# A gain multiplied onto head outputs in PSUM, and a weight chunk split at another place and time

## The diff under test

The product with g_gla is applied to the head outputs in PSUM, as two products of 128x256 ahead of the computation of the roots, after the squares have been taken; the product of the opened gate with g_gla is gone. The hi part of chunk C_WQ + 1 goes to place ("H", 2), which the first output chunk had, in place of the place it shared with C_WQ. Its hi copy on ScalarE and its lo part on GpSimd move from the expert stage to the end of the mixer stage.

```diff
--- before.py
+++ after.py
@@ -118,6 +118,7 @@
     gate = ((("H", 0), t[5]), (("H", 1), ("L", 0)), (("H", 2), own_span), (t[3], ("L", 1)))
     places.update({C_OUT + i: at for i, at in enumerate(out)})
     places.update({C_WQ + h: (raw[h], t[4] if h in range(2, PH, 2) else t[1]) for h in range(PH)})
+    places[C_WQ + 1] = raw[1], ("H", 2)
     places[C_PLE] = t[2], ("L", 2)
     places.update({C_GATE + i: at for i, at in enumerate(gate)})
     return places
@@ -482,7 +483,7 @@
                 pool.wait_ge(m["xb_hi"], i + 1)
                 G.tensor_tensor(x_before[t][1], x_before_raw[t], x_before[t][0].bitcast(F32), ALU.subtract)\
                     .then_inc(m["xb_lo"], 1)
-            for n in W.ON_POOL[:-2]:
+            for n in W.ON_POOL[:-1]:
                 W.lo(pool, n)
 
         def scalar(act):
@@ -653,6 +654,7 @@
             W.hi(act, C_OUT + 3)
             cat_hi(1)
             W.hi(act, C_WQ)
+            W.hi(act, C_WQ + 1)
             for c in range(NC_):
                 act.wait_ge(m["x_turned"], c + 1)
                 A(hT[0][:, 2 * c:2 * c + 2, :], columns(x_turned(ps, c)), ACT.Copy).then_inc(m["hT_hi"], 1)
@@ -839,6 +841,10 @@
             def heads_roots():
 
                 dve.wait_ge(m["o_summed"], GH)
+
+                for j in range(2):
+                    heads = ps[:, 4 + j, 0:CW].rearrange("p (c d) -> p c d", c=GP)
+                    TT(heads, heads, g_gla.rearrange("p (c j d) -> p c j d", c=GP, j=2)[:, :, j, :], ALU.mult)
                 steps(TS(o_v[:], o_v[:], 1.0 / GDV, EPS, ALU.mult, ALU.add))
                 steps(inverse_root(nc, steps, o_v[:], o_y[:], o_t[:], o_h[:]))
 
@@ -881,7 +887,6 @@
             cat_lo(0)
             heads_roots()
             dve.wait_ge(m["opened"], 1)
-            steps(TT(opened, opened, g_gla, ALU.mult))
             open_heads()
             cat_lo(1)
             dve.wait_ge(m["peer_in"], 16)
@@ -1307,7 +1312,6 @@
             nc.gpsimd.iota(iota_i[:], pattern=[[1, TOPK]], base=0, channel_multiplier=0).then_inc(m["iota"], 1)
             pool.wait_ge(m["iota"], 1)
             nc.gpsimd.tensor_copy(iota[:], iota_i[:]).then_inc(m["iota"], 1)
-            W.lo(pool, C_WQ + 1)
             for i in range(SLOTS):
                 if i % HALF == 0:
                     pool.wait_ge(m["expert_ready"], i // HALF + 1)
@@ -1360,7 +1364,6 @@
 
             query(0)
             score(0)
-            W.hi(act, C_WQ + 1)
             softmax(0)
             query(1)
             score(1)
```

## The computation

```python
oa = rms_norm(oa, g_gla_out[i]).reshape(...) * jax.nn.silu(ra)     # GLA heads, 4 of width 128
x = x + jnp.concatenate([oa, ob], axis=-1) @ w_out[i]
# peer(rms_norm(x, g_peer)): 8 heads, 16 experts each, out of 16384
qr = (hf @ w_q).reshape(t, PEER_HEADS, 2, PEER_HALF)
sc = jnp.einsum('thcd,hcnd->thcn', qr, sub_keys)
s_top, i_top = lax.top_k(sc, PEER_TOPK)
best, pos = lax.top_k(all sums of two s_top, PEER_TOPK)            # 16 experts of each head
ub = jnp.take(u_table, ib, axis=0);  a = jnp.einsum('td,thkd->thk', xb, ub)
act = gelu(a) * softmax(best)
vb = jnp.take(v_table, ib, axis=0);  x = x + jnp.einsum('thk,thkd->td', act, vb)
```

## The kernel as it stood

| what | value |
|---|---|
| runs | 703.69, 726.27, 726.24 us (median 726.24) |
| profiled execution, slowest core | 700.4 us (cores 684.5 to 700.4) |
| mean granted TensorE clock, by core | 0.933 to 0.953 |
| TensorE / VectorE / ScalarE / GpSimd busy | 541.4 / 411.3 / 295.7 / 247.2 us |
| gathers (DMA queue 0) | 134.23 MB, 57.0% of 16 engines' span |
| chain that ended last | TensorE 39%, DMA 36% (gathers alone 32%), VectorE 14%, ScalarE 6% |
| hi copy of a chunk (L186) | 1.906 us mean |
| lo part of a chunk on VectorE (L191) | 2.570 us mean |

### Its profile

One profiled execution on the slowest core, in us unless ns is written; L12 is line 12 of the kernel. 1 busy time (PEld: TensorE's weight loads), 2 busy tenths in 40 slices (PEclk: granted clock), 3 DMA queues, 4 the chain that ended last, 5 costly groups with the idle time before them and its releaser, 6 DMA issues.

```text
span 700.4 us, 7079 instructions; the slowest of 8 cores (684.5 to 700.4 us)
## 1 busy us (share of the span) xinstructions
PE 541.4 (77%) x2420; PEld 356.7 (51%) x2420; DVE 411.3 (59%) x872; ACT 295.7 (42%) x633; POOL 247.2 (35%) x176
## 2 busy tenths in 40 slices
PE   3898989999999856776775875975866857867565
PEld 3897889988889743332331432422422422422145
DVE  3957468543533466755746747647638647653357
ACT  5730645243225443344353533534434443543343
POOL 2997032032005823423333333432533335334211
PEclk9999999699999985899999998998999989989988
DMA  8842253141069876999999999999999999999980
GB/s 226 292 129 59 73 163 98 61 121 61 1 205 321 271 234 224 322 327 345 333 337 337 324 344 342 333 334 318 341 335 332 342 326 330 331 346 327 342 286 30
DMA packets 33206, 178.62 MB, mean 255 GB/s; under 512 B 3713, under 2 KB 10258, under 8 KB 13074
## 3 DMA queue, kind: packets, MB, share of 16 engines
q0 software_dynamic: 18432, 134.23, 57.0%
q1 hardware_dynamic: 14738, 43.94, 20.2%
HBM read 177.24 MB, written 0.52 MB: 254 GB/s over the span
## 4 chain that ended last, share of the span: by engine, by line
PE 39%; DMA 36%; DVE 14%; ACT 6%; issue 3%; POOL 0%; SPq 0%; DVEq 0%; ACTq 0%
DMA x_rows<-in_experts,x_expert 32%; PE ps L1593 10%; PE ps L916 8%; DVE x_rows L1488 4%; PE ps L925 4%; PE ps L1110 2%; PE ps L1643 2%; DMA big_raw<-in_xT 2%; PE ps L1098 2%; PE ps L1206 1%; DMA m_late_raw<-in_w_chunks 1%; PE ps L1064 1%; PE ps L1076 1%; ACT x_diag L1359 1%; DVE big L191 1%
## 5 line engine op out<-in xcount | busy, mean ns | idle before, releaser
L1593 PE MATMUL ps<-x_rows,x_diag 128*128 128x512 f32 x508 | 267.2, 655 | 109.8 <-ACT x_diag L1359 109.4
L1488 DVE CUSTOM_DVE_ANT_0 x_rows<-x_rows,xg 128x1024 f32<-128x1024 f32 x128 | 156.1, 1225 | 147.1 <-DMA x_rows<-in_experts,x_expert 146.5
L1317 POOL DMA_INDIRECT x_rows<-in_experts,x_expert x128 | 143.6, 1122 | 255.0 <-PE ps L1593 245.3
L1593 PEld LDWEIGHTS ps<-x_rows,x_diag 128*128 128x128 f32 x508 | 94.7, 205 | 237.3 <-ACT x_diag L1359 162.1
L1350 ACT ACTIVATE x_acts<-x_dots,s_norm 128x1 f32<-128x1 f32 x128 | 37.6, 294 | 221.7 <-DVE x_dots L1488 220.8
L916 PE MATMUL ps<-w_H,big 128*128 128x256 f32 x320 | 65.6, 300 | 0.0
L1565 PE MATMUL ps<-big,hT 128*128 128x256 f32 x168 | 55.1, 430 | 7.2 <-POOL big L191 7.0
L916 PEld LDWEIGHTS ps<-w_H,big 128*128 128x128 f32 x320 | 54.7, 206 | 0.7 <-issue 0.6
L1359 ACT ACTIVATE x_diag<-s_ident,x_weight 128x128 f32<-128x128 f32 x127 | 51.0, 401 | 4.2
L916 PE MATMUL ps<-w_L,big 128*128 128x256 f32 x160 | 47.4, 296 | 0.0
L1565 PEld LDWEIGHTS ps<-big,hT 128*128 128x128 f32 x168 | 30.5, 218 | 26.8 <-issue 19.7
(11 more groups left out here) (291 smaller groups left out, 845.1 us busy)
## 6 DMA issues: line engine op xcount, KB each, us to landing
w_L_raw<-in_w_chunks SPq DMA_DIRECT2D x13, 1024.0 KB, 7.7
big_raw<-in_w_chunks SPq DMA_DIRECT2D x8, 1024.0 KB, 10.8
big_raw<-in_xT SPq DMA_DIRECT2D x8, 512.0 KB, 12.5
big_raw<-in_x_before SPq DMA_DIRECT2D x6, 512.0 KB, 4.2
w_H_raw<-in_w_chunks SPq DMA_DIRECT2D x3, 1024.0 KB, 9.4
m_late_raw<-in_w_chunks SPq DMA_DIRECT2D x2, 1024.0 KB, 10.1
x_rows<-in_experts,x_expert POOLq DMA_INDIRECT x128, 13.6
m_k_raw<-in_w_chunks SPq DMA_DIRECT2D x1, 1024.0 KB, 10.5
```

What stands on the lines that cost most here:

```text
L1317: nc.gpsimd.indirect_dma_start(rows[i % RING][:], None, a["experts"], bass.IndirectOffsetOnAxis(ap=expert[:, i:i + 1], axis=0))\
L1488: V.tensor_tensor_reduce(out=u, in0=u, in1=xg[:], scale=1.0, scalar=0.0, op0=ALU.mult, op1=ALU.add, accum_out=dots[:, i:i + 1]).then_inc(m ...
L1593: last = mm(ps[:, 4 + half, :], diag[i % DIAG][:], rows[i % RING][:, D + half * BANK:D + (half + 1) * BANK], start=(i == 0), stop=(i == LA ...
```

## Expected

Two serial stretches ahead of the 128 expert gathers, the long part of the span, were taken to pass their losses on to the end: 703.7 - 2.0 - 3.3 = 698.4, predicted 698.5 us, range 692 to 721.

## Timing with the edit

Faster: a run takes 0.76% less time than it did.

The changed kernel takes 697.41 us (median of 5 runs, 695.52 to 698.63, mean 697.2). The kernel before was run twice more; its median over all five runs is 703.69 us, and the three that count here took 701.76, 702.33 and 703.69 us (mean 702.6). The ratio is 0.9924, with a 95% interval of 0.9906 to 0.9942: 5.3 us less (by the interval 4.1 to 6.6), within 2%.

A forecast was written before the change was run, and what follows sets the result against it.

The forecast's parts named there:

- First stretch: Behind Silu: without the 4.09 us gate product VectorE could be 4.1 us earlier, TensorE only 1.97 us; 2.0 us booked.
- Second stretch: Before the first expert indices: moving GpSimd's split lets a small VectorE cast take 0.18, not 3.51 us; 3.3 us booked.
- The second query's earlier matmuls: Matmuls from 260.90 come earlier with the moved chunk, but the first gather doesn't wait for them; nothing booked.
- The new costs: At the output projection: ScalarE's hi copy (about 1.9 us) leaves about 1 us of room; GpSimd's moved split stretches nothing.
- the gains reach the end nearly whole: The long expert gathers start at the first expert indices, so time lost ahead of them should reach the end nearly whole.

## Review

### Why the prediction was right

**The main cause.** The gain comes from two VectorE instructions on the serial path ahead of the expert gathers that were stuck behind a GpSimd instruction: the product of the gate with g_gla (4.09 us, of which about 2.1 counted) and a cast of 128x32 words (3.51 us, against 0.18). In the slowest core before, the product ends at 234.42, 0.55 us after GpSimd's split (233.87), and the cast at 260.88, 0.04 us after one (260.84). With the split held back until the product was done, the same product took 0.69 us. The blocking goes both ways: the next split, which began before the product's end, took 5.02 us, against 4.60 us in the changed kernel. With a split of the same size, whose result nobody reads, put back at the old moment into the changed kernel, the cast took 3.51 us again and the ratio to the kernel before rose from 0.9924 to 0.9975.

The Trainium skill, "SBUF — State Buffer", "Who interferes with whom", says that VectorE and GpSimd share one pair of SBUF ports as an exclusive lock, that a VectorE instruction with two SBUF inputs contends with a GpSimd instruction that reads SBUF, and that one with at most one SBUF input outside the 2-port modes doesn't. It says that a cast can enter a 2-port mode, in which whoever issues first holds the pair for its whole instruction. The traces agree: 4.09 and 0.69 us for the product with and without the overlap, 3.51 and 0.18 us for the cast, and products of PSUM with one SBUF operand keep their 0.42 us beside a split. That the ports are the reason is the page's account; the runs here show the overlap and its price.

**First stretch, forecast at 2.0 us: right.** The step was that VectorE gains 4.1 us but TensorE only its idle 1.97 us. Over 8 cores the heads open 4.84 us after Silu before and 0.74 us after it now, and the projected x is ready 10.07 and 7.94 us after Silu, 2.1 us less. With this part alone the kernel took 701.75 us, ratio 0.9978 (0.9960 to 0.9996), 1.5 us less by the runs (0.3 to 2.8, so the runs alone can't size it to 0.1 us).

**Second stretch, forecast at 3.3 us: right.** The stretch from the first scores to the first gather fell from 10.77 to 7.44 us on every core. With this part alone the kernel took 700.27 us, ratio 0.9960 (0.9939 to 0.9981), 2.8 us less by the runs (1.3 to 4.3).

**The second query's earlier matmuls, forecast at nothing: right.** They end at 254.66 in the changed kernel, but the copy of that query stands behind head 0's softmax on ScalarE and starts at 261.21. The run with the unread split put back kept these matmuls early and lost the gain of the second stretch.

**The new costs, forecast at nothing: right for the ones named, one was missed.** The hi copy on ScalarE leaves 1.08 us of idle time behind it, where about 1 us was forecast, the moved split stretches nothing, and the two products in PSUM take 0.75 us together, in time in which VectorE would have waited (it still idles 3.50 us before the heads are opened). What the sum lacked is 0.28 us: from the last scaled x to the scores it takes 6.74 us and not 6.46, in all four kernels in which the second query's matmuls follow the score matmuls at once, and in none of the other three. Before the copy of the scores ScalarE idles 1.14 us behind the score matmuls, against 0.86 us in the kernel before. What in that order makes it late was not tried.

**The sum.** 2.13 + 3.33 - 0.28 = 5.18 us from Silu to the first gather, measured 33.62 - 28.41 = 5.21, and 5.3 us by the ratio of the runs; the forecast was 5.3 us. It was taken off 703.7 us, which turned out the slowest of the three runs of before that count (mean 702.6); that gave 698.4, put down as 698.5; the median is 697.41, and most of that 1.1 us is the starting point. That the gains reach the end nearly whole was also a step: from the first gather on, the kernels take 433.4 and 433.5 us. But this stage varies by 5 us between cores of one run, and the interval of the ratio is 4.1 to 6.6 us, so that the three figures agree to 0.1 us is in part luck. The five runs lie between 695.52 and 698.63 us, so the range, 692 to 721 us, was wider on its upper side than the result needed.

### What to carry to other kernels

Look for VectorE instructions that take many times what the same form takes elsewhere in the trace, and that end when a GpSimd instruction ends; reading one operand from PSUM, or moving the GpSimd work to a time when VectorE has only PSUM operands or waits, gives that time back. Count it only as far as the next engine was idle for it: here 4.1 us of VectorE were worth 2.1 us, and holding GpSimd back instead was worth nothing that the runs resolve (ratio 1.0009, interval 0.9992 to 1.0025), since TensorE then waited for the split. An instruction of 32 words a partition can be the costliest step of a serial stretch if it meets the wrong neighbour.

### What the runs showed of the hardware that was not expected

- A wait of GpSimd for its own subtraction, put behind it and ahead of the first gather, was costly though the subtraction had long ended. The gather started 6.7 to 8.3 us after the end of the subtraction, the profile showing no releaser on seven of the eight cores; without that wait it followed the indices, 3.92 us after the end of the subtraction on all eight. The stretch from scores to first gather was 13.75 against 10.78 us, and the kernel's ratio 1.0038 against 0.9975. Why the wait costs this was not tried.
- TensorE's clock falls to its low level during the output projection on some cores only. In the slowest core of after the granted clock was 0.62 from 230.0 to 234.5 us, a mean over both levels (1.2 and 2.4 GHz), after a stretch from 226 to 230 us in which TensorE was busy 1.48 of 4.00 us. On core 4 of the same run, whose TensorE was busy 3.34 us of the 4.00, it was 1.00 in those 4.5 us:

```profile
226.00:230.00 4.00, 1.48 (x12) 1.31 (x11) 0.79 (x5) 2.60 (x3) 0.64 (x1) 1.00 0.75 285
230.00:234.50 4.50, 4.50 (x23) 4.27 (x23) 1.13 (x4) 2.11 (x2) 4.50 (x2) 0.62 1.00 324
```

  These are two stretches of the slowest core of after; the columns are busy time (instructions) of TensorE, its weight loads, VectorE, ScalarE and GpSimd, then the granted clock, the DMA share and GB/s. On this core the first product of the projected x with g_peer starts 9.44 us after Silu, on core 4 7.89 us after it. Core 5, at 0.50 in the same 4.5 us, has 10.67 us. In the kernel before, the slowest core, from which the forecast was read, has 11.64 us at a clock of 0.67 from 234.5 to 239.0 us, where the median is 10.07. So single cores differ by 1.5 to 2.8 us with the clock, as much as the whole first gain of 2.1 us, and the medians over 8 cores are the safer reading.
